# Expert entry and extra chunks of a two-layer trunk: samples' root and shifts early, ranks ahead of two tiles, row turns of extra chunks one step forward

## The chip, the cores and the metric

One core of one Trainium2 chip runs the whole step in one launch. The metric is the device time in microseconds (us), the median of the runs. All times below are in us unless marked ns.

## What is computed

A decoder trunk of two layers over 576 tokens of width 1024: 512 of one prompt and 64 of eight samples. Each layer is a token mixer (layer 0 a gated delta rule, layer 1 a complex diagonal state space model) followed by a mixture of experts, with an RMSNorm, shift and scale ahead of each. The change touches the experts only:

```
def hier_moe(h, w_rg, b_rg, w_re, b_re, w1, w3, w2):
    t = h.reshape(-1, D_MODEL)
    lg = (t @ w_rg + b_rg)                      # 4 groups
    g_idx = argmax(lg); p_group = softmax(lg)[g_idx]
    le = (t @ w_re + b_re)  of that group       # 4 experts of the group
    top_p, top_i = top_k(softmax(le), 2)
    top_p = top_p / sum(top_p) * p_group
    hid = silu(t @ w1[e]) * (t @ w3[e])         # 16 experts, width 256
    out = sum over the two chosen e of top_p * (hid @ w2[e])
```

## The kernel before

Tokens lie transposed (features on partitions) in `xT` and `hT`. Every engine has its own program, written by hand, and they meet at semaphores (`wait_ge`, `then_inc`); the order of lines is the order on each engine. `begin(name)` takes the next of four PSUM buffers and waits until its last user has been read.

**Entry of a layer's experts.** TensorE (`route`, L1166) takes the logits and the sum of squares of each token, which ScalarE has copied to `rt_rows` as rows, and turns them (`rt`, L1179: five products of two passes each). It then turns the tokens into rows, tile by tile (`token_rows_of`, L1172: `tm0` to `tm4`, four tiles of 128 tokens and one of 64), with the samples' sum of squares (`srt`, L1185: eight products over `zT`) behind the first tile. ScalarE (`rows_out`) takes the root of the tokens' sums (L1587) and that of the samples' sums (L1591), and copies each tile out of PSUM, scaled (L1600); SyncE stores each tile to `xs` (L550). GpSimd (`sample_shifts`, L2831) forms the samples' shifts less the prompt's (L2835), multiplies them by the samples' root (L2839) and adds them to the samples' columns of `hT` (L2840); `tm4` waits for that. VectorE (`moe`, L2381) turns logits into choices, one hot, up to a scan over tokens (L2407, `one_hots_ready`); TensorE counts ranks (`rk`, L1195 and L1196), in program order behind `tm4`; VectorE goes on from the ranks (L2417) to marks of slots (L2420), TensorE makes the table of slots (L1208, L1214), and VectorE writes the list of tokens `token_of` (L2437). GpSimd picks the rows of the first chunks from `xs` by that list (L2760) once all five tiles are stored.

**Expert loop.** A chunk is up to 128 tokens of one expert; there is one for each of the 16 experts, and extra ones where an expert has more than 128. A turn of two chunks on TensorE: hidden products (`hidden`, L1229, 64 of them), the eight transposes of the next chunk's rows (`turn_rows`, L1220), outputs (`outputs`, L1237). ScalarE takes silu (L1613), VectorE the product with it (L2477), the shift of the next chunk's turned rows (L2480) and the copy of the outputs (L2485); SyncE loads the next weights (L560 to L566) and stores the outputs to `ys` (L569). Ahead of the last turn the second slot table is made (`tkc`, `tkd`, list at L2510), which is used for extra chunks.

**Extra chunks.** Their number `n_over` is read from `over` by each engine (`value_load`: L1282 on TensorE, L579 on SyncE, L2516 on VectorE) after the last turn, and each chunk is under a test (`If`, L1285 on TensorE). SyncE loads the weights of the first two (`overflow_load`, L573, L581) behind the stores of the last two chunks. For each extra chunk TensorE waits for weights and rows, turns the rows, waits for VectorE's shift (L2522), runs the hidden products and the outputs; VectorE has waited for the stores of the last regular results (L2515) before the first of them, and copies each one's outputs (L2530). GpSimd stores these (L2786), and then gathers each token's two results (L2791).

Of the kernel before, what the change touches and what calls it, by code (L numbers as in the profile page):

```python
# [140 lines left out]
def trunk(nc, d, o, book):  # L141
    units = ring_units()
    unit_no = {u: n for n, u in enumerate(units)}
    with ExitStack() as ctx:
# [351 lines left out]
        def _(sp):  # L496
# [45 lines left out]
            def moe_loads(layer):  # L542
# [11 lines left out]
                def turn(i, last=False):  # L554
                    for j in range(2):
                        slots = [(first + 3 * j + x) % NSLOT for x in range(3)]
                        if not last:
# [9 lines left out]
                                slot_loaded[slots[2]], up(slot_loaded[slots[2]], by=16))  # L567
                        sp.wait_ge(yc_ready, i * 2 + (done + j + 1))
                        sp.dma_start(ys_chunks[i * 2 + j], yc[j]).then_inc(ys_stored[j], 16)  # L569
                        if last:  # L570
                            overflow_load(j, j)
# [237 lines left out]
        def _(pe):  # L809
# [356 lines left out]
            def route(layer, i):  # L1166
# [9 lines left out]
                pe.wait_ge(dve_drained, at(f"pads{layer}"))  # L1176
                ps = begin(f"rt{layer}")
# [4 lines left out]
                token_rows_of(*tiles[0])  # L1182
                ps = begin(f"srt{layer}")
                for k in range(KD):
                    mm = pe.matmul(ps[:, 0, 0:TS], ones[:, :], zT[:, k, SEQ:T], start=(k == 0), stop=(k == KD - 1))  # L1185
                mm.then_inc(acc_full, 1)
                for tile in tiles[1:4]:
                    token_rows_of(*tile)
                pe.wait_ge(pool_order, at(f"hs{i}"))
                token_rows_of(*tiles[4])  # L1190
# [6 lines left out]
                          skip_group_check=True).then_inc(acc_full, 1)  # L1197

# [42 lines left out]
            def moe(layer):  # L1241
# [10 lines left out]
                def turn(i, last=False):  # L1252
                    for j in range(2):
# [7 lines left out]
                        if not (last and j == 1):  # L1261
                            pe.wait_ge(xc_loaded[1 - j], i * 16 + (16 * (E // 2) * layer + 16 + 16 * j))
                            turn_rows(xc[1 - j], xt_acc).then_inc(xt_full, 1)
                        pe.wait_ge(slot_loaded[slots[2]], i * 16 + loaded[2])
# [11 lines left out]
                pe.wait_ge(dve_drained, at(f"read:tkd{layer}"))  # L1276
                turn(E // 2 - 1, last=True)
# [3 lines left out]
                pe.wait_ge(overflow_known, layer + 1)  # L1281
                n_over = pe.value_load(over[0:1, 8:9], min_val=0, max_val=NOVER)  # L1282
# [258 lines left out]
        def _(act):  # L1541
# [36 lines left out]
            def rows_out(layer):  # L1578

                act.wait_ge(acc_full, filled(f"rtf{layer}"))  # L1580
                if layer == 0:
# [3 lines left out]
                act.wait_ge(act_drained, now(act_drained))  # L1585
                act.wait_ge(acc_full, filled(f"rt{layer}"))
                act.activation(rtv["r5"], flatbuf(f"rt{layer}", 5, 32)[:, :, 20], ACT.Sqrt, bias=small[:, 0:1],  # L1587
                               scale=1.0 / D).then_inc(act_drained, up(act_drained, f"root{layer}"))
                act.wait_ge(act_drained, now(act_drained))
                act.wait_ge(acc_full, filled(f"srt{layer}"))  # L1590
                act.activation(rb[:, 0:TS], buf(f"srt{layer}")[:, 0, 0:TS], ACT.Sqrt, bias=small[:, 0:1],  # L1591
                               scale=1.0 / D).then_inc(act_drained, up(act_drained, f"read:srt{layer}"))
# [306 lines left out]
        def _(dve):  # L1899
# [481 lines left out]
            def moe(layer, i, m):  # L2381

                r = rtv
                if layer:
                    route_pads(layer)
                dve.wait_ge(act_drained, at(f"root{layer}"))
# [87 lines left out]
                def turn(i, first=False, last=False):  # L2474
                    for j in range(2):
                        dve.wait_ge(s1_ready, i * 2 + (done + j + 1))
                        tt(hid[j], s1[j], acc[:, H_ACC, 1, 0:2 * P], ALU.mult).then_inc(hid_ready, 1)  # L2477
                        if not (last and j == 1):
                            dve.wait_ge(xt_full, i * 2 + (done + j + 2))
                            tt(xcT[1 - j], xt_acc, shift, ALU.add).then_inc(xt_out, 1)  # L2480
                        dve.wait_ge(y_full, i * 2 + (done + j + 1))
# [30 lines left out]
                dve.wait_ge(dve_drained, now(dve_drained))  # L2512
                turn(E // 2 - 1, last=True)
                for s in ys_stored:
                    dve.wait_ge(s, 16 * (E // 2) * (layer + 1))  # L2515
# [444 lines left out]
```

## Time and profile before

| | us |
|---|---|
| median of 3 runs (1441.61 to 1446.44) | 1444.02 |
| the profiled execution's own time | 1441.24 |
| its span, first to last instruction | 1439.6 |
| TensorE busy, share of the span | 89% |
| VectorE, ScalarE, GpSimd busy | 43%, 18%, 12% |

A row of the timeline reads: start, duration, engine (PE is TensorE, DVE VectorE, ACT ScalarE, POOL GpSimd, SP SyncE; a "q" marks the engine's sequencer), line of the kernel, operation, tiles written and read, shapes, how many instructions of that group were merged; in brackets the engine's idle time before it and what ended that. A row of a window gives for each engine the busy time and the number of instructions, then the granted TensorE clock as a share of full speed (0.50 is 1.2 GHz, 1.00 is 2.4 GHz) and the traffic.

### The profile page before, as it was taken

To read this page: it belongs to the slowest core of one execution; us is meant where nothing else is said; L and a number is where in the kernel's file an instruction comes from. 1 tells how busy PE (TensorE), PEld (TensorE's weight loads), DVE (VectorE), ACT (ScalarE), POOL (GpSimd) and SP (SyncE) were. 2 spreads that over 40 slices of the span, in tenths; PEclk is the share of its full clock that TensorE was granted. 3 is DMA by queue.
4 is the path that set the end of the run, shared out by engine and by line. 5 is a ranking of instruction groups with operands and counts; after the bars stand their busy time and mean duration, and the time that the engine had idled before them with its cause. 6 is when DMAs were issued, how large, how long until landed. Compare 5 with 4: busy or idle time off the path is not lost. (4 is left out here: it accounts for less than half of the span.)

```text
span 1439.6 us, 23111 instructions
## 1 busy us (share of the span) xinstructions
PE 1284.7 (89%) x9534; PEld 1052.5 (73%) x9534; DVE 616.8 (43%) x1200; ACT 256.8 (18%) x358; POOL 170.6 (12%) x292
## 2 busy tenths in 40 slices
PE   5999999999988999789999569989999789999845
PEld 4777777788788867578887467877777578887634
DVE  3634444476623446532222189875121432222117
ACT  3412122243121300300000063201000300000003
POOL 0012112110000200136200210100000100000020
PEclk9899999999899889889999869969999789999986
DMA  8567557602122415469999362697321269999633
GB/s 344 210 249 293 215 225 293 263 25 63 45 46 68 154 42 171 168 239 347 398 367 342 140 249 64 118 191 209 139 86 59 97 242 353 342 352 348 257 116 141
DMA packets 109639, 290.40 MB, mean 202 GB/s; under 512 B 40369, under 2 KB 66737, under 8 KB 85745
## 3 DMA queue, kind: packets, MB, share of 16 engines
q1 hardware_dynamic: 101024, 256.68, 50.5%
q0 software_dynamic: 8528, 32.51, 6.4%
q8 instruction: 62, 1.02, 0.3%
q14 instruction: 25, 0.20, 0.0%
HBM read 243.23 MB, written 45.93 MB: 201 GB/s over the span
## 5 line engine op out<-in xcount | busy, mean ns | idle before, releaser
L834 PE MATMUL acc<-hT,ring 128*128 128x288 f32 x1280 | 322.0, 411 | 9.1 <-DVE hT L1929 7.7
L834 PEld LDWEIGHTS acc<-hT,ring 128*128 128x128 f32 x1280 | 242.9, 192 | 79.5 <-issue 14.3
L1229 PEld LDWEIGHTS acc<-zT,ring 128*128 128x128 f32 x2176 | 253.5, 195 | 24.2 <-issue 13.4
L1229 PE MATMUL acc<-zT,ring 128*128 128x128 f32 x2176 | 254.7, 279 | 9.4 <-DVE zT L2522 5.9
L1237 PE MATMUL acc<-ring,zT 128*128 128x512 f32 x272 | 124.9, 602 | 9.8 <-DVE zT L2477 6.1
L2477 DVE TENSOR_TENSOR zT<-zT,acc 128x256 f32<-128x256 f32 x32 | 13.5, 421 | 201.9 <-ACT zT L1613 201.9
L1237 PEld LDWEIGHTS acc<-ring,zT 128*128 128x128 f32 x272 | 48.9, 189 | 65.6 <-issue 63.2
L834 PE MATMUL acc<-yT,ring 128*128 128x288 f32 x384 | 94.3, 407 | 0.0
L834 PEld LDWEIGHTS acc<-yT,ring 128*128 128x128 f32 x384 | 72.6, 190 | 20.3 <-issue 0.5
L1613 ACT ACTIVATE zT<-acc 128x256 f32<-128x256 f32 x32 | 12.3, 383 | 387.9 <-PE acc L1229 387.9
L2485 DVE COPY yT<-acc 128x1024 f32<-128x1024 f32 x32 | 39.2, 1224 | 88.0 <-PE acc L1237 88.0
L2760 POOL DMA_INDIRECT yT<-xs,token_of x36 | 34.3, 953 | 324.0 <-PE acc L1220 270.3
L1512 PE MATMUL acc<-yT,ring 128*128 128x288 f32 x256 | 65.3, 416 | 0.9 <-DVE rb L1987 0.7
L2178 DVE TENSOR_SCALAR big<-yT,extra 128x512 f32<-128x512 f32 x24 | 11.9, 497 | 115.3 <-ACT yT L1717 111.7
L1512 PEld LDWEIGHTS acc<-yT,ring 128*128 128x128 f32 x256 | 49.3, 195 | 15.7 <-issue 2.2
L2180 DVE SCALAR_TENSOR_TENSOR big<-yT,extra,big 128x512 f32<-128x512 f32 x72 | 54.1, 752 | 2.6
L876 PE MATMUL acc<-ring,zT 128*32 128x128 f32 x1536 | 49.8, 283 | 3.7 <-DMA ring<-in_w_mod_mix 3.7
L2690 DVE TENSOR_TENSOR big<-acc,extra 128x576 f32<-128x576 f32 x8 | 6.1, 758 | 108.3 <-ACT extra L1885 108.2
L1301 PE MATMUL acc<-cst,big 128*128 128x128 f32 (+1 forms) x80 | 15.8, 365 | 38.4 <-DVE big L2543 38.4
L1220 PE MATMUL acc<-cst,yT 128*128 128x128 f32 x272 | 37.1, 282 | 13.9 <-DMA yT<-xs,token_of 13.2
L876 PEld LDWEIGHTS acc<-ring,zT 128*32 128x32 f32 x1536 | 42.1, 113 | 8.0 <-issue 2.8
L1301 PEld LDWEIGHTS acc<-cst,big 128*128 128x128 f32 (+1 forms) x80 | 13.1, 198 | 41.9 <-DVE big L2543 41.6
(462 smaller groups left out, 1597.3 us busy)
## 6 DMA issues: line engine op xcount, KB each, us to landing
ring<-in_w SPq DMA_DIRECT2D x102, 1024.0 KB, 8.2
ring<-in_w_mod_mix SPq DMA_DIRECT2D x24, 1024.0 KB, 10.9
ring<-in_w_mod_ffn SPq DMA_DIRECT2D x24, 1024.0 KB, 8.9
ring<-in_w_in SPq DMA_DIRECT2D x16, 1024.0 KB, 13.0
ys<-yT SPq DMA_DIRECT2D x32, 512.0 KB, 9.2
ring<-in_glu SPq DMA_DIRECT2D x8, 1024.0 KB, 7.4
ys<-S SPq DMA_DIRECT2D x2, 2048.0 KB, 21.6
big<-in_s SPq DMA_DIRECT2D x8, 512.0 KB, 5.0
```

What stands on the lines that cost most here:

```text
L834: mm = pe.matmul(ps[:, b, 0:HT], w[:, k, :], rhs[:, k, HT * b:HT * b + HT], start=(k == 0), stop=(k == KD - 1))
L876: mm = pe.matmul(ps[B * g:B * g + B, 0, 0:P], c32[:, 4 * kh + k, :], w[:, k, P * g:P * g + P], start=(kh == 0 and k == 0), stop=(kh == 1 a ...
L1220: mm = pe.transpose(xt[:, k, :], x[:, P * k:P * (k + 1)], cst[:, IDENT, :])
L1229: mm = pe.matmul(acc[:, H_ACC, x, P * f:P * (f + 1)], wv[:, f, k, :], xt[:, k, :], start=(k == 0), stop=(k == KD - 1), skip_group_check=True)
L1237: mm = pe.matmul(y[:, b, :], hd[:, P * f:P * (f + 1)], w2[:, D * f + 512 * b:D * f + 512 * (b + 1)], start=(f == 0), stop=(f == 1))
L1301: mm = pe.transpose(out[:, k, :], otok[t % 2][0:n, P * k:P * (k + 1)], cst[0:n, IDENT, 0:n])
L1512: mm = pe.matmul(ps[:, b, 0:HT], w[:, m % 2, k, :], yT[:, k, HT * b:HT * b + HT], start=(k == 0), stop=(k == KD - 1))
L1613: act.activation(s1[j], acc[:, H_ACC, 0, 0:2 * P], ACT.Silu).then_inc(s1_ready, 1)
L2180: step(stt(dst, raw[m % 2][:, j:j + SEQ], cw[:, m, j:j + 1], dst, ALU.mult, ALU.add))
L2477: tt(hid[j], s1[j], acc[:, H_ACC, 1, 0:2 * P], ALU.mult).then_inc(hid_ready, 1)
L2485: dve.tensor_copy(yc[j], acc[:, Y_ACC + j].rearrange("p b c -> p (b c)")).then_inc(yc_ready, 1)
L2760: pool.indirect_dma_start(xc[p], None, xs[0:T, :], bass.IndirectOffsetOnAxis(ap=tokens, axis=0)).then_inc(loaded, 16)
```

## The change

At the entry: the samples' sum of squares is taken as one product from the row that is already in `rt_rows`, ahead of the tokens' turns; ScalarE takes the samples' root first; GpSimd makes only the differences of the shifts, and VectorE multiplies and adds them; on TensorE the ranks stand behind three of the five tiles.

```diff
-                token_rows_of(*tiles[0])
-                ps = begin(f"srt{layer}")
-                for k in range(KD):
-                    mm = pe.matmul(ps[:, 0, 0:TS], ones[:, :], zT[:, k, SEQ:T], start=(k == 0), stop=(k == KD - 1))
-                mm.then_inc(acc_full, 1)
-                for tile in tiles[1:4]:
+                ps = begin(f"srt{layer}")                       # now ahead of rt
+                pe.matmul(ps[:, 0, 0:TS], bc(cst[:, MISC, 92], 1, P), rt_rows[:, SEQ:T], start=True, stop=True).then_inc(
+                    acc_full, 1)
...
+                for tile in tiles[0:3]:
                     token_rows_of(*tile)
-                pe.wait_ge(pool_order, at(f"hs{i}"))
-                token_rows_of(*tiles[4])
                 pe.wait_ge(one_hots_ready, 3 * layer + 1)
...
+                token_rows_of(*tiles[3])                        # behind the ranks
+                pe.wait_ge(dve_drained, at(f"hs{i}"))
+                token_rows_of(*tiles[4])
...
+                dve.wait_ge(pool_order, at(f"dsh{i}"))          # VectorE, ahead of the root's reciprocal
+                dve.wait_ge(act_drained, at(f"read:srt{layer}"))
+                shifts, inputs = rb[:, TS:T].rearrange("p (k n) -> p k n", k=KD), hT[:, :, SEQ:T]
+                step(tt(shifts, shifts, bc(rb[:, 0:TS], 1, KD), ALU.mult))
+                tt(inputs, inputs, shifts, ALU.add).then_inc(dve_drained, up(dve_drained, f"hs{i}"))
...
-                step(tt(shifts, shifts, bc(rb[:, 0:TS], 1, KD), ALU.mult))          # GpSimd
-                tt(inputs, inputs, shifts, ALU.add).then_inc(pool_order, up(pool_order, f"hs{i}"))
```

At the end of the experts: TensorE and VectorE read `n_over` ahead of the last turn; in its second chunk, and in each extra chunk, the rows of the next extra chunk are turned between hidden products and outputs, under a test, and shifted by VectorE there; SyncE issues the first two extra chunks' weights once the outputs are full, ahead of the store; VectorE waits for the store of a result just before the copy that overwrites it.

```diff
+                        if last:                                # SyncE
+                            sp.wait_ge(y_full, i * 2 + (done + j + 1))
+                            overflow_load(j, j)
                         sp.wait_ge(yc_ready, i * 2 + (done + j + 1))
                         sp.dma_start(ys_chunks[i * 2 + j], yc[j]).then_inc(ys_stored[j], 16)
-                        if last:
-                            overflow_load(j, j)
...
+                        else:                                   # TensorE, last turn, second chunk
+                            with pe.If(n_over > 0):
+                                pe.wait_ge(over_tokens[0][layer], 16)
+                                turn_rows(xc[0], xt_acc).then_inc(over_xt_full[layer], 1)
...
+                pe.wait_ge(overflow_known, layer + 1)
+                n_over = pe.value_load(over[0:1, 8:9], min_val=0, max_val=NOVER)
                 turn(E // 2 - 1, last=True)
...
                             pe.wait_ge(over_loaded[p][layer], i * 48 + 48)
-                            pe.wait_ge(over_tokens[p][layer], i * 16 + 16)
-                            turn_rows(xc[p], xt_acc).then_inc(over_xt_full[layer], 1)
                             pe.wait_ge(over_xt_out[layer], i * 2 + (p + 1))
                             hidden(w1, w3, xcT[p]).then_inc(over_h_full[layer], 1)
+                            with pe.If(n_over > i * 2 + (p + 1)):
+                                pe.wait_ge(over_tokens[1 - p][layer], i * 16 + (16 + 16 * p))
+                                turn_rows(xc[1 - p], xt_acc).then_inc(over_xt_full[layer], 1)
...
-                for s in ys_stored:                             # VectorE
-                    dve.wait_ge(s, 16 * (E // 2) * (layer + 1))
...
+                            if first:                           # VectorE, ahead of the copy of an extra result
+                                dve.wait_ge(ys_stored[p], 16 * (E // 2) * (layer + 1))
```

VectorE's shifts of the extra chunks move in the same way as the turns.

## Rows read from the trace of the kernel before

**Rows 1.** Timeline, entry of layer 0: products and tiles, roots, scan
```profile
590.33 1.61 PE L1179 MATMUL acc<-cst,extra 128*128 128x21 f32 x10 [0.82 <-ACT extra L1583]
...
592.04 0.26 ACT L1587 ACTIVATE extra<-acc,small 128x5 f32<-128x5 f32 x1 [1.76 <-PE acc L1179]
...
593.51 3.51 PE L1185 MATMUL acc<-zT,ones 128*128 128x64 f32 x16
...
596.82 5.89 PE L1172 MATMUL acc<-cst,hT 128*128 128x128 f32 x32
597.12 0.31 ACT L1591 ACTIVATE rb<-acc,small 128x64 f32<-128x64 f32 x1 [4.82 <-PE acc L1185]
...
597.29 0.36 DVE L2407 TENSOR_TENSOR_SCAN extra<-extra 128x96 f32<-128x96 f32 x1
...
601.94 2.25 ACT L1600 ACTIVATE big<-acc,extra 128x1024 f32<-128x1024 f32 x2 [0.28 <-PE acc L1172]
```

**Rows 2.** Timeline, entry of layer 0, on from the ranks
```profile
603.16 0.39 DVE L2417 TENSOR_TENSOR extra<-acc,extra 128x80 f32<-128x80 f32 x2 [2.92 <-PE acc L1196]
...
605.48 1.45 PE L1208 MATMUL acc<-zT,extra 128*32 128x128 f32 x20 [2.36 <-DVE zT L2420]
...
608.27 0.17 DVE L2437 CAST token_of<-acc 128x16 int32<-128x16 f32 x1
...
617.58 9.44 PE L1229 MATMUL acc<-zT,ring 128*128 128x128 f32 x64 [1.39 <-DVE zT L2458]
```

**Rows 3.** DMA issues, KB each, us to landing, in 604:606 and 1144:1146: last tile's store
```profile
xs<-big SPq DMA_DIRECT2D x1, 256.0 KB, 2.9
...
xs<-big SPq DMA_DIRECT2D x1, 256.0 KB, 4.6
```

**Rows 4.** Timeline, entry of layer 1: last tiles' copies, first pick
```profile
1140.90 3.40 ACT L1600 ACTIVATE big<-acc,extra 128x1024 f32<-128x1024 f32 x3 [0.59 <-PE acc L1172]
...
1149.68 1.02 POOL L2760 DMA_INDIRECT yT<-xs,token_of  x1 [9.12 <-DMA xs<-big]
```

**Rows 5.** Windows in layer 0's entry: length, busy (x), granted clock, DMA share, GB/s
```profile
591.10:601.30 10.20, 10.20 (x50) 10.20 (x50) 7.11 (x21) 3.57 (x5) 2.54 (x2) 0.50 0.18 72
601.40:608.20 6.80, 3.56 (x38) 2.45 (x36) 4.08 (x15) 5.84 (x9) 0.00 (x0) 1.00 0.67 236
608.20:621.90 13.70, 6.26 (x28) 5.89 (x29) 5.94 (x24) 0.03 (x1) 5.91 (x17) 0.50 0.35 115
```

**Rows 6.** Timeline, layer 1: last two chunks, then the two extra ones
```profile
1328.35 7.41 PE L1229 MATMUL acc<-zT,ring 128*128 128x128 f32 x64 [0.33 <-DVE token_of L2510]
...
1340.36 7.31 PE L1229 MATMUL acc<-zT,ring 128*128 128x128 f32 x64
...
1343.05 1.34 SPq L581 DMA_DIRECT2D ring<-in_w  x3
...
1348.76 3.67 PE L1237 MATMUL acc<-ring,zT 128*128 128x512 f32 x8 [1.09 <-DVE zT L2477]
...
1357.29 1.23 DVE L2522 TENSOR_TENSOR zT<-acc,modT 128x1024 f32<-128x1024 f32 x1 [3.60 <-DMA ys<-yT]
1358.57 9.30 PE L1229 MATMUL acc<-zT,ring 128*128 128x128 f32 x64 [4.37 <-DVE zT L2522]
...
1375.01 7.41 PE L1229 MATMUL acc<-zT,ring 128*128 128x128 f32 x64 [1.57 <-DVE zT L2522]
```

**Rows 7.** Line L581, six weight loads of extra chunks: time to landing
```profile
DMA to landing us min/median/max: 4.9/7.6/10.1
```

**Rows 8.** Lines L1282, L1283, and L1285 in 809:812: ns min/median/max, first and last start
```profile
L1282 PEldq TENSOR_LOAD <-over x2: 312/399/486, 809.1 to 1348.8; - x2
...
L1283 PEldq MOVE  x2: 29/29/29, 810.0 to 1349.6; - x2
...
L1285 PEldq COMPARE_BRANCH  x2: 358/1851/3344, 810.2 to 810.7; - x2
```

**Rows 9.** Timeline, end of layer 0: a sum over 128x512 on VectorE
```profile
844.95 0.69 DVE L2558 TENSOR_TENSOR xT<-xT,big 128x512 f32<-128x512 f32 x1
```

More of the change, by code:

```diff
@@ L1280, in moe @@
                     book["unit_read", first + 3 * E - 6 + j] = state["n"]
-                pe.wait_ge(overflow_known, layer + 1)
-                n_over = pe.value_load(over[0:1, 8:9], min_val=0, max_val=NOVER)
                 with pe.Fori(0, NOVER // 2) as i:
@@ L1585, in rows_out @@
                 act.wait_ge(act_drained, now(act_drained))
+                act.wait_ge(acc_full, filled(f"srt{layer}"))
+                act.activation(rb[:, 0:TS], buf(f"srt{layer}")[:, 0, 0:TS], ACT.Sqrt, bias=small[:, 0:1],
+                               scale=1.0 / D).then_inc(act_drained, up(act_drained, f"read:srt{layer}"))
+                act.wait_ge(act_drained, now(act_drained))
                 act.wait_ge(acc_full, filled(f"rt{layer}"))
@@ L1588, in rows_out @@
                                scale=1.0 / D).then_inc(act_drained, up(act_drained, f"root{layer}"))
[L1589 to L1592, printed above, removed]
                 act.wait_ge(act_drained, now(act_drained))
@@ L2480, in turn @@
                             tt(xcT[1 - j], xt_acc, shift, ALU.add).then_inc(xt_out, 1)
+                        else:
+                            with dve.If(n_over > 0):
+                                dve.wait_ge(over_xt_full[layer], 1)
+                                tt(xcT[0], xt_acc, shift, ALU.add).then_inc(over_xt_out[layer], 1)
                         dve.wait_ge(y_full, i * 2 + (done + j + 1))
@@ L2512, in moe @@
                 dve.wait_ge(dve_drained, now(dve_drained))
+                n_over = dve.value_load(over[0:1, 8:9], min_val=0, max_val=NOVER)
                 turn(E // 2 - 1, last=True)
-                for s in ys_stored:
-                    dve.wait_ge(s, 16 * (E // 2) * (layer + 1))
-                n_over = dve.value_load(over[0:1, 8:9], min_val=0, max_val=NOVER)
                 def overflow_turn(i, first=False):
@@ L2520, in overflow_turn @@
                         with dve.If(n_over > i * 2 + p):
-                            dve.wait_ge(over_xt_full[layer], i * 2 + (p + 1))
-                            tt(xcT[p], xt_acc, shift, ALU.add).then_inc(over_xt_out[layer], 1)
                             dve.wait_ge(over_s1_ready[layer], i * 2 + (p + 1))
@@ L2525, in overflow_turn @@
                             tt(hid[p], s1[p], acc[:, H_ACC, 1, 0:2 * P], ALU.mult).then_inc(over_hid_ready[layer], 1)
+                            with dve.If(n_over > i * 2 + (p + 1)):
+                                dve.wait_ge(over_xt_full[layer], i * 2 + (p + 2))
+                                tt(xcT[1 - p], xt_acc, shift, ALU.add).then_inc(over_xt_out[layer], 1)
                             dve.wait_ge(over_y_full[layer], i * 2 + (p + 1))
-                            if not first:
+                            if first:
+                                dve.wait_ge(ys_stored[p], 16 * (E // 2) * (layer + 1))
+                            else:
                                 dve.wait_ge(over_stored[layer], i * 32 + (16 * p - 16))
@@ L2834, in sample_shifts @@
                 shifts = rb[:, TS:T].rearrange("p (k b s) -> p k b s", k=KD, s=LS)
-                step(tt(shifts, bc(modT[:, m, 0:KD, 1:9], 3, LS), bc(bc(modT[:, m, 0:KD, 0], 2, NSEQ), 3, LS),
-                        ALU.subtract))
-                pool.wait_ge(act_drained, at(f"read:srt{i // 2}"))
-                shifts, inputs = rb[:, TS:T].rearrange("p (k n) -> p k n", k=KD), hT[:, :, SEQ:T]
-                step(tt(shifts, shifts, bc(rb[:, 0:TS], 1, KD), ALU.mult))
-                tt(inputs, inputs, shifts, ALU.add).then_inc(pool_order, up(pool_order, f"hs{i}"))
+                tt(shifts, bc(modT[:, m, 0:KD, 1:9], 3, LS), bc(bc(modT[:, m, 0:KD, 0], 2, NSEQ), 3, LS),
+                   ALU.subtract).then_inc(pool_order, up(pool_order, f"dsh{i}"))
                 pool.wait_ge(pool_order, now(pool_order))
```

## The prediction

> **What bounds the kernel now.** I read the page first: TensorE is by far the busiest engine, so a change pays where TensorE stands still, and such places are few. Three timelines show the ones that this change touches: the entry of the experts of layer 0 [rows 1, 2], the same entry of layer 1 [rows 4], and the end of layer 1's experts, where two extra chunks run [rows 6]. In layer 0 the tests on TensorE [rows 8] skip over the extra chunks: no product of one stands behind its experts.
>
> At the entry the reader is to see one queue. VectorE has its scan of the chosen experts ready at 597.65 (597.29 + 0.36), but the rank sums stand on TensorE behind all five row transposes, which end at 602.71, so VectorE goes on only at 603.16 [rows 1, 2]. Two things must be done before the first pick of tokens: VectorE's token list (608.27 + 0.17 = 608.44) and the last of the stores of token rows. In layer 0 the list comes last: the rows of the last store are out of ScalarE at 604.19 (601.94 + 2.25) and land 2.9 after the issue, at 607.1 [rows 1 to 3]. In layer 1 the store comes last: out of ScalarE at 1144.30, it takes 4.6, and the pick at 1149.68 is released by it [rows 3, 4]. So two chains run side by side here, 1.3 apart at most, and shortening one alone brings little.
>
> At the end of layer 1 the pitch from one chunk to the next is 12.01 (1328.35 to 1340.36). The first extra chunk starts only 18.21 after that, at 1358.57: VectorE shifts its rows at 1357.29, after a wait of 3.60 for the store of the last result. The second starts another 16.44 later, because its transposes and its shift stand after the first one's outputs [rows 6].
>
> **The end of layer 1.** The edit puts an extra chunk's eight transposes and its shift between the hidden products and the outputs of the chunk before, the place they have in the loop, and VectorE's wait for the stores goes to just before the copy that needs it. If nothing else is late, both extra chunks run at the loop's pitch: 1340.36 + 12.01 = 1352.37 and 1364.38 instead of 1358.57 and 1375.01. That is 10.63 less at the second one [rows 6], and what follows (its outputs, copy, store, gather) is unchanged. What is late next is the weights. SyncE now issues them after the outputs are full, ahead of the store. The last outputs are full at 1352.43 (1348.76 + 3.67), those before them a pitch earlier, near 1340.5; up to now the first weight went out at 1343.05 [rows 6]. Some 0.9 for reading and testing the count, as on TensorE [rows 8], gives first issues near 1341.4 and 1353.3 and third ones 1.0 later. The slowest landing took 10.1 [rows 7], so the weights are there by 1352.5 and 1364.4 at the latest: a stall of 0 to 0.2. I take 0. The store of the last result now lies behind 3 MB of weights on SyncE; VectorE's copy of the second chunk waits for it, but only near 1376, and GpSimd needs the first chunk's copy, near 1366, not sooner. That store costs nothing unless it lands later than that. TensorE's new wait, for an extra chunk's rows, stands ahead of the outputs; both chunks' rows are asked for at the list of 1328.35 and one chunk later, as in the loop, where no output is held up by it.
>
> **What this costs.** TensorE reads the number of extra chunks before the last pair of chunks, in both layers, behind its wait for the last slot table; its next instruction, the hidden product at 1328.35, waits for VectorE's list already [rows 6], so nothing hides the read. Before, it stood where matmuls were queued. From the read to the step behind it are 0.9 and 0.8 [rows 8]. The sum takes 0.9 in each layer: +1.8; the bounds are 0.3 (the read alone) and 1.1 each. VectorE's own read falls into its wait for the next hidden product. The new tests on TensorE come while it stands 1.09 idle ahead of the outputs [rows 6]; of the two tests behind layer 0's experts one took 0.36 and one 3.34 [rows 8]. I take 0, with 2.3 (3.34 less 1.09) as the other end for one in each layer. The Trainium skill, in "Runtime: NRT & Kernel Launch", section "Instruction fetch mechanics", says that a taken branch whose target is not in the pages held has to wait for a fetch; that speaks against this change and is the third rival. The same section prices a register load at about 200 ns; the row here has 312 to 486 ns, and by the page's figure alone the sum would be near -13.6.
>
> **The entry, layer 0.** Removed on TensorE: sixteen passes of the samples' sum, 3.51 [rows 1]. Added: one product from a row that holds the sum already, two passes of 0.16 by the row of ten (1.61), so +0.3 before the roots. VectorE gets two sums over 128x512 from GpSimd, 0.69 each [rows 9]; they start when the samples' root is ready. That is near 591.1: product, then a root of 0.31. They end at 592.6, when the tokens' root (592.30 now, 0.3 later then) is ready too [rows 1]. So VectorE's chain is late by 0.3 (bounds 0.2 and 0.6), and its scan ends at 597.95. GpSimd loses this work; nothing waits for GpSimd there until the first pick.
>
> TensorE now has three tiles ahead of the ranks. At the low clock (0.50 in 591.1 to 601.3 [rows 5]) a pass takes 0.22 (3.51 / 16 [rows 1]), a tile 1.76, so three tiles after 592.2 end near 597.5, before the scan. The ranks (four passes, 0.9, and 0.4 to reach VectorE) let VectorE go on at 599.2 instead of 603.16: 4.0 earlier. But the last two tiles, sixteen passes or 3.5, then run from 598.8 to 602.3, while the slot marks are ready at 605.48 - 4.0 = 601.5 [rows 2]. The slot table waits 0.8, and the token list comes 3.2 earlier, at 605.3. The other chain: the last tile is in PSUM at 602.7, ScalarE copies it in 1.12 (2.25 for two; it is free by then, since the samples' root at 597.12 no longer stands ahead of the copies [rows 1]), and the store takes 2.9 [rows 3]: 606.7. So the store comes last now, and the pick moves from 608.44 to 606.7: -1.7. Bounds: 0 and -3.2 (the list last).
>
> **The entry, layer 1.** The same steps from its own rows: VectorE's list comes some 3 earlier. The last tile is copied by 1144.3, as before [rows 4], but the first three stores left 3 earlier, and the queue that made 4.6 of the last one has run empty. With 2.9 [rows 3] it lands at 1147.2 instead of 1148.9: -1.7. Bounds: 0 (4.6 again) and -2.6.
>
> The first expert of a layer runs partly at the low clock: 9.44 for its hidden product against 7.31 later [rows 2, 6], with 0.50 granted until 621.9 [rows 5]. If the clock rises no earlier than now, half of what the entry gains is lost there: up to +0.9 a layer. I take 0.
>
> **The sum.** -10.6 - 1.7 - 1.7 + 1.8 = -12.2, against the profiled execution's 1441.24 (span 1439.6): 1429.0. The median of the three runs is 1444.02, 2.8 above that execution, so I predict 1444.02 - 12.2 = 1431.8.
>
> **Rivals.** (1) The entry gives nothing: the last store lands as late as now or the clock eats the gain. For it: layer 1's 4.6; against it: the stores before it leave earlier. -8.8: 1435.2. (2) The clock rises within the entry and the token list is last: -3.2 and -2.6 there. For it: the clock was up from 601.4 on [rows 5]. -14.6: 1429.4. (3) TensorE's new tests wait for code, one in each layer, as at 3.34: +4.6, so 1436.4. For it the one long test [rows 8]; against it that the new blocks are short, eight transposes each, and the test beside the long one took 0.36. (4) Slower: TensorE now pauses (some 0.5, and 0.9 in layer 1) before the ranks, and the clock that came back at 601.4 stays low into the expert loop. At half the clock a turn loses about 6.7 in the hidden product (64 passes at 0.22 instead of 7.31) and 3.7 in the outputs, 10.4 together. It decides from 12.2 / 2 = 6.1 a layer, 0.6 of a turn; one turn in each layer gives +20.8, 1452.6. Against it: TensorE is busy for only 6.26 of the 13.70 before 621.9, and the clock comes back within the first product all the same [rows 2, 5]. (5) The end doesn't move, because the weights or the store hold each extra chunk as before: -1.6, 1442.4. Against it: the landing times above.
>
> **How the numbers follow.** Forecast 0.68, rivals 0.13, 0.08, 0.06, 0.03 and 0.02. About 0.3% (4.3) is what a measurement of this kernel can tell from no change, so faster means below 1439.7. Forecast and rivals 1 to 3 lie there, save for a tail where several of their costs meet: 0.93 faster, 0.04 the same, 0.03 slower. The range goes down to rival 2 with the least cost of the reads (1428.2) and the runs' own spread, 1426.5, and up to rival 3 and a spread of that kind, 1437.5.
>
> **What would show it.** In the profile after: the two extra hidden products start 12.0 and 24.0 after the last regular one, with no wait for a store before the first; the weights land just ahead of them; in both layers some 0.9 of idle time before the last pair's first hidden product. At the entry: rank sums ahead of the fourth tile, VectorE's step after them some 4 earlier, and the pick released by the stores in both layers. The prediction is wrong if the second extra chunk starts more than 25 after the last regular one, or if either pick has not moved by 1.

## The result, and the profile after

The changed kernel took 1435.03 us (median of 7 runs, 1425.88 to 1437.09) beside 1441.61 for the kernel before (7 runs, 1438.91 to 1446.44): a ratio of 0.9938, 95% interval 0.9916 to 0.9961. By the ratio that is 8.9 less (5.6 to 12.1); the two medians lie 6.6 apart. A second comparison of the same two kernels (g1 below) gave 1430.30 beside 1442.59, ratio 0.9911 (0.9886 to 0.9936), 12.8 less (9.2 to 16.4). The forecast was 12.2 less, just outside the first interval and inside the second; its 1431.8 was counted from 1444.02, the median of the first three runs of the kernel before. The sum nearly held, but two of its terms did not: it is luck that their errors cancel.

Which terms these are is best seen by cutting each profiled execution into stretches, from the start times of five rows: the first product of a layer's entry (before: the turn of logits, after: the samples' sum), the first pick, the first hidden product, the first gather of results.

| stretch | before | after | after, again (g1) |
|---|---|---|---|
| up to layer 0's entry | 590.33 | 590.69 | 589.65 |
| A: entry to first pick, layer 0 | 18.98 | 15.34 | 15.36 |
| pick to first hidden product | 8.27 | 8.32 | 8.15 |
| B: first hidden product to first gather, layer 0 | 201.71 | 204.93 | 203.44 |
| C: first gather to layer 1's entry | 310.72 | 307.66 | 315.53 |
| D: entry to first pick, layer 1 | 19.67 | 15.96 | 17.07 |
| pick to first hidden product | 7.90 | 7.82 | 8.73 |
| E: first hidden product to first gather, layer 1 | 237.46 | 229.53 | 231.66 |
| from there to the end | 44.51 | 43.87 | 43.42 |
| span | 1439.6 | 1424.1 | 1433.0 |

The change touches A, B, D and E. C holds the rest of layer 0 and layer 1's mixer, where not a line is altered, and yet two executions of the same changed kernel differ there by 7.87. Without C, the first one is 12.4 shorter than before (15.5 - 3.1), the second 11.4 (6.6 + 4.8). So a single profile of this kernel has to be read by its stretches, not by its span.

**The entry of layer 0.** Timeline of the changed kernel; it answers to [rows 1, 2]:

```profile
590.69 0.43 PE L1179 MATMUL acc<-extra,cst 128*128 128x64 f32 x2 [0.83 <-ACT extra L1588]
...
592.52 5.36 PE L1173 MATMUL acc<-cst,hT 128*128 128x128 f32 x24
...
597.93 0.36 DVE L2417 TENSOR_TENSOR_SCAN extra<-extra 128x96 f32<-128x96 f32 x1
...
598.34 0.46 PE L1192 MATMUL acc<-extra,ones 128*128 128x96 f32 x2 [0.46 <-DVE extra L2417]
...
598.85 1.91 PE L1173 MATMUL acc<-cst,hT 128*128 128x128 f32 x16
599.05 0.39 DVE L2427 TENSOR_TENSOR extra<-acc,extra 128x80 f32<-128x80 f32 x2 [0.19 <-PE acc L1193]
...
599.99 2.26 ACT L1605 ACTIVATE big<-acc,extra 128x1024 f32<-128x1024 f32 x2 [0.89 <-PE acc L1173]
...
604.16 0.17 DVE L2447 CAST token_of<-acc 128x16 int32<-128x16 f32 x1
...
606.03 1.15 POOL L2775 DMA_INDIRECT yT<-xs,token_of  x1 [80.39 <-DMA xs<-big]
```

The reader is to see three things. The three tiles end at 597.88, just before the scan, and VectorE goes on from the ranks at 599.05, 4.1 earlier than in [rows 2]. The last two tiles take 1.91, not 3.5, because the clock is up by then. And the pick, at 606.03 instead of 609.31 (590.33 + 18.98), is released by the stores (`xs<-big`), no longer by the list, which is ready at 604.33. The last store is out of ScalarE at 602.25 and takes 2.9, so it lands near 605.2, where it landed at 607.1 before and the list was ready at 608.44. Windows of the same stretch, against [rows 5] (columns as there; a window's clock is the last figure but two):

```profile
591.50:598.40 6.90, 6.44 (x32) 6.04 (x31) 6.04 (x22) 2.96 (x5) 0.00 (x0) 0.51 0.22 87
598.40:605.20 6.80, 4.21 (x42) 2.97 (x42) 5.48 (x21) 5.77 (x8) 0.00 (x0) 1.00 0.72 260
605.20:618.90 13.70, 6.49 (x29) 6.12 (x30) 4.99 (x20) 0.55 (x2) 5.92 (x17) 0.50 0.35 116
```

The stretch at 1.2 GHz (0.50) is 6.8 to 6.9 long instead of the 10.20 of [rows 5]. In layer 1 the pick is released by a store again, as in [rows 4]. The first row below is ScalarE's copy of layer 1's last two tiles ([rows 4] has the last three in one row):

```profile
1136.95 2.26 ACT L1605 ACTIVATE big<-acc,extra 128x1024 f32<-128x1024 f32 x2 [1.11 <-PE acc L1173]
...
1142.90 1.00 POOL L2775 DMA_INDIRECT yT<-xs,token_of  x1 [118.32 <-DMA xs<-big]
```

Layer 1's last store, 4.6 in [rows 3], in this profile and in that of the same kernel again (g1; DMA issues, us to landing last):

```profile
xs<-big SPq DMA_DIRECT2D x1, 256.0 KB, 2.9
...
xs<-big SPq DMA_DIRECT2D x1, 256.0 KB, 4.0
```

**The read ahead of the last pair.** Timeline, the last list of each layer and the hidden product behind it; the second pair answers to the first line of [rows 6], 7.41 behind 0.33 of idle time:

```profile
785.35 0.17 DVE L2524 CAST token_of<-acc 128x8 int32<-128x8 f32 x1 [0.56 <-PE acc L1214]
...
786.89 10.26 PE L1229 MATMUL acc<-zT,ring 128*128 128x128 f32 x64 [1.65 <-issue]
...
1321.49 0.17 DVE L2524 CAST token_of<-acc 128x8 int32<-128x8 f32 x1 [0.56 <-PE acc L1214]
...
1322.54 8.76 PE L1229 MATMUL acc<-zT,ring 128*128 128x128 f32 x64 [1.16 <-DVE token_of L2524]
```

In the kernel before, layer 0 has the same idle time and the same product there as layer 1:

```profile
788.67 7.41 PE L1229 MATMUL acc<-zT,ring 128*128 128x128 f32 x64 [0.33 <-DVE token_of L2510]
```

So TensorE now stands idle 1.65 and 1.16 instead of 0.33, and then the product itself is longer, 10.26 and 8.76 instead of 7.41. The windows of layer 0's read show why:

```profile
784.80:786.90 2.10, 0.40 (x3) 0.34 (x3) 0.17 (x1) 0.00 (x0) 0.94 (x1) 0.81 1.12 211
786.90:792.00 5.10, 5.10 (x24) 5.10 (x25) 0.00 (x0) 0.00 (x0) 0.00 (x0) 0.50 0.88 346
```

TensorE is busy for 0.40 of 2.10, and behind that the clock stands at 1.2 GHz (0.50): in the first 5.10 of the product only some 24 of its 64 passes run. That gives 1.32 + 2.85 = 4.2 in layer 0 and 0.83 + 1.35 = 2.2 in layer 1, where the forecast had 0.9 each. (In layer 0, 1.0 of it is taken up again before the gather, so stretch B is 3.2 longer.) The read's own row, against [rows 8]:

```profile
L1282 PEldq TENSOR_LOAD <-over x2: 375/616/857, 785.5 to 1321.7; - x2
```

**The end of layer 1.** Timeline: the last regular hidden product, the weights and hidden products of the two extra chunks, the first gather; it answers to [rows 6]:

```profile
1335.82 7.31 PE L1229 MATMUL acc<-zT,ring 128*128 128x128 f32 x64
...
1336.85 1.29 SPq L582 DMA_DIRECT2D ring<-in_w  x3
...
1347.73 7.34 PE L1229 MATMUL acc<-zT,ring 128*128 128x128 f32 x64
...
1348.72 1.91 SPq L582 DMA_DIRECT2D ring<-in_w  x3
...
1360.23 7.41 PE L1229 MATMUL acc<-zT,ring 128*128 128x128 f32 x64 [0.47 <-DMA ring<-in_w]
...
1380.25 0.93 POOL L2806 DMA_INDIRECT big<-ys,row_of  x1 [4.15 <-issue]
```

The extra chunks start 11.91 and 24.41 behind the last regular one, where they started 18.21 and 34.65 behind it: 10.24 less at the second. No store holds the first; the second waits 0.47 for its weights. In the second profile of the same kernel (g1) that wait is longer:

```profile
1344.16 7.31 PE L1229 MATMUL acc<-zT,ring 128*128 128x128 f32 x64
...
1357.06 1.99 SPq L582 DMA_DIRECT2D ring<-in_w  x3
...
1369.55 7.41 PE L1229 MATMUL acc<-zT,ring 128*128 128x128 f32 x64 [1.31 <-DMA ring<-in_w]
```

There the second extra chunk starts 25.39 behind the last regular one.

### The profile page after: what moved, and what is told of

It reads as the page before. It is cut to its first block, busy times and chain, and to the rows that moved or that the text cites. A ratio compares the mean times of both kernels' runs of the same rounds, so it can differ in the third digit from the quotient of the medians.

```text
span 1424.1 us, 23059 instructions
## 1 busy us (share of the span) xinstructions
PE 1279.8 (90%) x9506; PEld 1047.2 (74%) x9506; DVE 615.5 (43%) x1204; ACT 256.8 (18%) x358; POOL 166.6 (12%) x288
## 4 chain that ended last, share of the span: by engine, by line
PE 50%; DVE 6%; DMA 5%; SPq 2%; ACT 2%; issue 2%; POOL 0%; POOLq 0%; DVEq 0%; ACTq 0%
PE acc L1229 17%; PE acc L835 11%; PE acc L1237 9%; PE acc L1517 5%; PE acc L1400 2%; PE acc L854 1%; DVE zT L2487 1%; SPq L761 1%; ACT zT L1618 1%; DMA big<-ys,row_of 1%; DMA s_y<-big 1%; DVE xT L2568 1%; SPq L753 1%; DMA s_lags<-rb 1%; DMA ring<-in_w 1%
## 5 line engine op out<-in xcount | busy, mean ns | idle before, releaser
L1722 ACT ACTIVATE yT<-acc 128x576 f32<-128x576 f32 x24 | 15.6, 651 | 155.7 <-PE acc L835 150.6
```

## The experiments

Each ratio is against the kernel before, with its 95% interval; the kernel before had a median of 1440.37 beside e1 to e4, 1440.35 beside f1 to f4 and 1442.59 beside g1 to g4. Where a difference is given in us, it is the ratio times that median.

| | ratio | A | B | C | D | E |
|---|---|---|---|---|---|---|
| before | 1 | 18.98 | 201.71 | 310.72 | 19.67 | 237.46 |
| e1, entry alone | 0.9938 (0.9915 to 0.9962) | 15.42 | 201.74 | 306.92 | 15.39 | 237.54 |
| f3, samples' root alone | 0.9938 (0.9921 to 0.9956) | 15.83 | 201.48 | 310.22 | 16.13 | 237.79 |
| f4, ranks alone | 1.0014 (0.9995 to 1.0032) | 18.05 | 201.16 | 317.55 | 19.04 | 239.31 |
| e2, extra chunks with the read | 0.9973 (0.9949 to 0.9997) | 18.98 | 203.95 | 313.78 | 19.61 | 230.05 |
| g2, extra chunks, read at the entry | 0.9920 (0.9895 to 0.9945) | 18.98 | 200.66 | 311.18 | 19.12 | 227.27 |
| e4, the read alone | 1.0043 (1.0022 to 1.0064) | 18.97 | 203.31 | 317.67 | 16.53 | 241.10 |
| g1, the change again | 0.9911 (0.9886 to 0.9936) | 15.36 | 203.44 | 315.53 | 17.07 | 231.66 |
| f1, the change, read covered | 0.9909 (0.9884 to 0.9934) | 15.41 | 201.62 | 306.28 | 15.96 | 227.97 |
| e3, the change, read at the entry | 0.9864 (0.9842 to 0.9887) | 15.34 | 200.44 | 308.68 | 16.88 | 227.61 |
| f2, e3 with earlier weights | 0.9863 (0.9843 to 0.9884) | 15.41 | 201.01 | 310.71 | 17.08 | 226.69 |
| g3, e3 with weights behind the store | 0.9903 (0.9871 to 0.9935) | 15.41 | 199.94 | 317.82 | 15.97 | 230.11 |
| g4, e3 with the old wait for stores | 0.9952 (0.9928 to 0.9975) | 15.39 | 200.34 | 317.72 | 15.96 | 235.72 |

**The two halves of the change.** Either half was put into the kernel before by itself: e1 has the entry's part of the diff, e2 the rest.

> Only the entry's edits; the extra chunks' code and the reads of their number stay as in the kernel before. Theory E (the clock rises inside the entry once the ranks stand ahead of two tiles, and the stores still come last): the first pick is 3.3 earlier in layer 0 and some 3.7 in layer 1, and the first hidden products start as much earlier; about -7, 1434.6 beside 1441.6. Rival (the prediction's sum, clock as before): -1.7 in each layer, -3.4, 1438.2. Neither expects a change at the end: first extra hidden product still some 18 behind the last regular one, the second 16.4 behind the first.

> Only the edits to the extra chunks, TensorE's read ahead of the last pair among them; the entry is as before. Theory R (the pause for the read also lets TensorE's clock fall, as in the changed kernel's trace: 1.3 idle and 2.85 in a longer hidden product in layer 0, 0.8 and 1.35 in layer 1): +4.2 +2.2 -10.2 = -3.8, 1437.8. Rival S (the read costs its idle time alone, the low clock behind it was chance): +1.3 +0.8 -10.2 = -8.1, 1433.5, with hidden products of 7.4 behind the read.

Measured: 1432.32 and 1436.06. The entry alone gives 8.9 less (5.5 to 12.2), nearer to theory E's 7 than to the forecast's 3.4, and its A and D are 3.6 and 4.3 shorter, with E as before. The extra chunks with the read give only 3.9 less (0.4 to 7.3): theory R's 3.8, while rival S's 8.1 lies outside. The two ratios multiply to 0.9911, which is g1's.

**The read.** e4 moves TensorE's read in the kernel before; e3 moves it in the changed kernel, to a place where TensorE waits for the layer's first rows:

```
                 pe.wait_ge(dve_drained, at(f"read:tkd{layer}"))
+                pe.wait_ge(overflow_known, layer + 1)                       # e4, in the kernel before
+                n_over = pe.value_load(over[0:1, 8:9], min_val=0, max_val=NOVER)
                 turn(E // 2 - 1, last=True)
...
+                pe.wait_ge(overflow_known, layer + 1)                       # e3, in the changed kernel
+                n_over = pe.value_load(over[0:1, 8:9], min_val=0, max_val=NOVER)
                 pe.wait_ge(xc_loaded[0], 16 * (E // 2) * layer + 16)
                 turn_rows(xc[0], xt_acc).then_inc(xt_full, 1)
```

> The kernel before with one thing moved: TensorE's read of the number of extra chunks ahead of the last pair. Theory R: in each layer 0.8 to 1.3 idle, then a stretch at granted clock 0.50 and a hidden product of 8.8 to 10.3 where it was 7.4: +6.4, 1448.0. Rival S: +2.1, 1443.7, and hidden products of 7.4.

> The changed kernel with one thing moved: TensorE reads the number of extra chunks ahead of the expert loop, where it stands idle for the first rows anyway, and not ahead of the last pair. Theory R: both pauses and the low clock behind them go, so the first hidden product of the last pair is back at 0.3 idle and 7.4 in both layers; 6.4 less than the changed kernel (1435.0), 1428.6. Rival S: 2.1 less, 1432.9. Third view (in layer 0 the gather waits for the last store and takes up what is won): layer 1's 2.2 alone, 1432.8, with layer 0's first gather where it was though the hidden products are 4 earlier.

Measured: 1446.54 for e4, 6.2 more (3.2 to 9.2), where theory R said 6.4 and rival S 2.1. For e3 1421.81: 19.6 less than before, that is 6.8 less than the change by its second comparison (the two intervals just touch) and 10.7 by its first. Timelines, hidden products behind the last list, of e4:

```profile
791.46 8.71 PE L1229 MATMUL acc<-zT,ring 128*128 128x128 f32 x64 [1.39 <-issue]
...
1337.14 8.93 PE L1229 MATMUL acc<-zT,ring 128*128 128x128 f32 x64 [1.12 <-DVE token_of L2510]
```

and of e3, with the second extra chunk's product below them:

```profile
783.86 7.41 PE L1229 MATMUL acc<-zT,ring 128*128 128x128 f32 x64 [0.33 <-DVE token_of L2524]
...
1317.08 7.41 PE L1229 MATMUL acc<-zT,ring 128*128 128x128 f32 x64 [0.33 <-DVE token_of L2524]
...
1354.05 7.41 PE L1229 MATMUL acc<-zT,ring 128*128 128x128 f32 x64 [1.12 <-DMA ring<-in_w]
```

The read alone lengthens the product in both layers, and without it there the product is as before. The third view, that layer 0's gather takes up what is won, falls: e3's stretch B is 200.44, 3.0 to 4.5 below the two profiles of the change. e3 also shows what is late next: 1.12 of waiting for the second extra chunk's weights.

Is it the pause, or the light work of the slot tables ahead of it? f1 keeps the read and puts work beside it:

```
                 pe.wait_ge(dve_drained, at(f"read:tkd{layer}"))
+                for k in range(8):
+                    pe.transpose(acc[:, H_ACC, 1, 0:P], cst[:, IDENT, :], cst[:, IDENT, :])
                 pe.wait_ge(overflow_known, layer + 1)
```

> The changed kernel with eight transposes of a constant (1.0 of TensorE time, into a PSUM region that the next hidden product overwrites; their result is used by nobody) issued just ahead of the read that stands before the last pair. The read itself stays. Theory P (the clock falls because TensorE stands still for the read): the transposes run during the read, the clock stays at 1.00 there and the hidden product is back at 7.4; what remains is some 1 of waiting in each layer: 4.4 less than the changed kernel (1435.0 in its own comparison, 1431.4 by its ratio to the kernel before here), 1427 to 1430.6. Rival L (it falls because of the light work before it, the two slot tables, read or no read): no gain, 1431 to 1435, hidden products of 8.8 to 10.3.

Measured: 1427.37, 13.1 less than before (9.5 to 16.7). The median lies in theory P's range, but the time settles nothing: the ratio is that of the change itself in g1 (0.9909 and 0.9911), and the six runs spread from 1420.54 to 1431.3. The profile decides. Timeline of f1, and a window of layer 0's read:

```profile
786.40 1.09 PE L1282 MATMUL acc<-cst 128*128 128x128 f32 x8 [0.33 <-DVE token_of L2526]
787.39 7.38 PE L1229 MATMUL acc<-zT,ring 128*128 128x128 f32 x64
...
1319.66 7.35 PE L1229 MATMUL acc<-zT,ring 128*128 128x128 f32 x64
```

```profile
787.40:794.70 7.30, 7.30 (x66) 7.30 (x66) 0.00 (x0) 0.00 (x0) 0.15 (x1) 1.00 0.74 282
```

The light work is the same, the read is the same, and with TensorE busy beside it the clock stays at 2.4 GHz: theory P. What is left of the read is the transposes' 1.0. A pause alone does not do it either: 1.09 of idle time ahead of the outputs, with full-speed products on both sides, costs no speed [rows 6]. So by the profiles it is the pause on top of the slot tables.

**The entry's two halves.** f3 takes the samples' sum and root and VectorE's two sums, and leaves the ranks behind all five tiles; f4 only moves the ranks:

```
-                for tile in tiles[1:4]:                      # f4, in the kernel before
+                for tile in tiles[1:3]:
                     token_rows_of(*tile)
-                pe.wait_ge(pool_order, at(f"hs{i}"))
-                token_rows_of(*tiles[4])
...
+                token_rows_of(*tiles[3])
+                pe.wait_ge(pool_order, at(f"hs{i}"))
+                token_rows_of(*tiles[4])
```

> The kernel before with only one half of the entry's edits: the samples' sum as one product ahead of the tokens' turns, their root first, the two sums on VectorE; the ranks stay behind all five tiles. Theory A (sixteen passes, 3.5, fewer ahead of everything move both the token list and the last store): list and store some 3 earlier in layer 0, store some 3 earlier in layer 1: -6, 1434.5, most of what the whole entry gave (-8). Theory B (both halves are needed, the ranks' place decides the list): -3, 1437.5.

> The kernel before with only the other half of the entry's edits: the rank sums stand behind three of the five tiles, the samples' sum stays sixteen passes. Theory A: the list comes some 2 earlier, but the last tile's store 0.5 to 0.9 later, and the store then decides: -0.8 in layer 0, +0.5 in layer 1, so -0.3, 1440.2. Theory B: -3, 1437.5. Where the clock rises earlier in the entry with the ranks in that place, that shows as a shorter stretch at 0.50 there than 10.2 in layer 0.

Measured: 1431.55 for f3, 8.9 less, the same ratio as the whole entry; 1441.11 for f4, no difference that the interval shows. Theory A holds against B, though its 6 for f3 is a little small (the interval is 6.3 to 11.4). The first pick of f3 is released by the list, and its stretch at 1.2 GHz is 6.8 long (a timeline's row and a window's):

```profile
605.47 1.15 POOL L2763 DMA_INDIRECT yT<-xs,token_of  x1 [80.89 <-DVE token_of L2440]
```

```profile
590.40:597.20 6.80, 6.80 (x34) 6.80 (x34) 5.87 (x21) 2.79 (x5) 0.00 (x0) 0.50 0.19 77
```

In f4 a store releases it, and the low stretch is as long as before:

```profile
607.14 1.15 POOL L2761 DMA_INDIRECT yT<-xs,token_of  x1 [8.19 <-DMA xs<-big]
```

```profile
589.90:600.10 10.20, 10.20 (x51) 10.20 (x51) 7.21 (x22) 3.62 (x5) 2.55 (x2) 0.50 0.19 74
```

So the clock rises earlier where the sixteen passes are gone, not where the ranks stand: the low stretch of layer 0's entry is 6.8 long in all nine profiles with the new sum, 10.2 in all five with the old one. Once the root is early the ranks' place is worth 0.4 in A (15.83 to 15.42); before that, 0.9. The differences in D are no larger than those between runs with the changed entry (15.39 to 17.08).

**The end without the read.** g2 is e2 with the read at the entry.

> Only the edits to the extra chunks, the entry as in the kernel before, and TensorE's read ahead of the expert loop (as in e3_read_at_entry). Theory: the extra chunks' gain without the cost of the read, -10.2, 1430.2 beside 1440.4; from layer 1's first hidden product to its first gather 227.6, where the kernel before has 237.5. Rival: part of what e3_read_at_entry won came from the entry's shorter stretch at the low clock, and the end alone gives -7 or less, 1433.4 or more.

Measured: 1429.88, 11.5 less (7.9 to 15.1), and E is 227.27 as expected. The extra chunks start at 12.34 and 24.27 behind the last regular one; the first waits 0.27 for its weights, the second for none.

**Weights and stores at the end.** Three variants of e3. f2 asks for two of an extra chunk's weights earlier, g3 puts all three behind the store again, g4 puts VectorE's wait for the stores back in its old place:

```
                         if last:                                            # f2, SyncE
+                            sp.wait_ge(h_full, i * 2 + (done + j + 1))
+                            overflow_load(j, j, part=(0, 1))
                             sp.wait_ge(y_full, i * 2 + (done + j + 1))
-                            overflow_load(j, j)
+                            overflow_load(j, j, part=(2,))
...
                 turn(E // 2 - 1, last=True)                                 # g4, VectorE
+                for s in ys_stored:
+                    dve.wait_ge(s, 16 * (E // 2) * (layer + 1))
```

> As e3_read_at_entry (1421.8), and in addition the first two weights of an extra chunk are asked for when the hidden products of the chunk before are full, as in the loop, and only the third with its outputs. Theory W (the second extra chunk waits for its weights, 1.1 in that run): the extra chunks follow at 11.9 each, no wait for weights, 1420.7. Rival: the last weight asked for decides and is still asked for with the outputs, or the loads only press on the result store and the rows: 0, 1421.8.

> As e3_read_at_entry (1421.8), with SyncE issuing an extra chunk's weights behind the store of the result again, as in the kernel before. Theory W: weights go out some 1.5 later and land some 1.5 later, so the first extra chunk waits about 1 and the second starts 1.4 later than in that run: 1423.2. Rival: the store in front frees the queue and the weights land in less time, no loss, 1421.8.

> As e3_read_at_entry (1421.8), with VectorE's wait for the stores of the last results back ahead of everything that it does for the extra chunks. Theory V (the store lies behind 3 MB of weights and lands 11 after its issue, at 1355.1 in that run, 6.4 after VectorE wants to go on): the first extra chunk's outputs and the second one's hidden products come some 5 later, 1427. Rival: with the turns moved the place of the wait no longer matters, 1421.8.

Measured: f2 1420.83 (0.9863, where e3 had 0.9864), so its gain of 0.9 in E cannot be told from nothing in the time; the wait for weights is gone. Timeline of f2, the two extra products:

```profile
1341.35 7.31 PE L1231 MATMUL acc<-zT,ring 128*128 128x128 f32 x64
...
1353.19 7.31 PE L1231 MATMUL acc<-zT,ring 128*128 128x128 f32 x64
```

g3 took 1430.31. Both extra products wait for weights:

```profile
1353.19 7.41 PE L1228 MATMUL acc<-zT,ring 128*128 128x128 f32 x64 [0.97 <-DMA ring<-in_w]
...
1366.85 7.41 PE L1228 MATMUL acc<-zT,ring 128*128 128x128 f32 x64 [1.57 <-DMA ring<-in_w]
```

The second starts 26.70 behind the last regular one, 1.7 later than e3's 25.03: theory W, a little over its 1.4. Its time is further from e3's than that (5.6 by the ratios, with intervals that overlap), and its C is the longest of the table; how much of the time is due to the weights stays open.

g4 took 1435.72, 12.7 more than e3 by the ratios. VectorE's wait and what stands behind it:

```profile
1354.85 0.47 SPq L572 DMA_DIRECT2D ys<-yT  x1
...
1365.51 0.15 DVE L2536 COPY token_now<-token_of 128x1 int32<-128x1 int32 x1 [13.26 <-DMA ys<-yT]
1366.05 5.15 PE L1237 MATMUL acc<-ring,zT 128*128 128x512 f32 x8 [7.01 <-DVE zT L2537]
1371.03 7.31 PE L1229 MATMUL acc<-zT,ring 128*128 128x128 f32 x64
```

The store goes out at 1354.85 behind three weights and releases VectorE 10.7 later; TensorE stands 7.01 idle, its outputs then run 5.15 instead of 3.70, and the second product starts 32.12 behind the last regular one, 7.1 later than in e3. Theory V's 5 had left out the slower outputs. E is 8.1 longer than e3's. The other 4.6 lies in no stretch that the edit touches; C is 9.0 longer in its profile, as in g3's. So the parts of the end need each other: with the weights ahead of the store, the store lands so late that the old wait would take back most of the gain.

**The change again.**

> The changed kernel itself, beside the others of this call. If the parts add up: the entry alone came to a ratio of 0.9938 and the extra chunks with the read to 0.9973, together 0.9911, 1427.6 beside 1440.4. Rival: the parts get in each other's way and the first comparison's median stands, 1435.0. In the profile the stretch from layer 0's first gather to layer 1's turns of logits (which the change doesn't touch) should differ from run to run by several us, and the read before the last pair should again be followed by hidden products of 8.8 to 10.3.

Measured: 1430.30, ratio 0.9911: the parts add up. The read is again followed by hidden products of 8.78 and 9.01. Window of layer 1's mixer in the two profiles of the same kernel, first the first one, then g1's:

```profile
940.00:1001.00 61.00, 56.55 (x595) 51.90 (x596) 43.52 (x99) 6.71 (x10) 0.00 (x0) 0.78 0.88 193
```

```profile
937.30:998.30 61.00, 56.22 (x566) 52.90 (x567) 44.23 (x102) 6.69 (x10) 0.13 (x1) 0.65 0.87 188
```

The granted clock is 0.78 in one and 0.65 in the other. 0.13 of 61 is 7.9 at full speed, about what their stretches C differ by.

## Why the prediction came out right

It said faster, by 12.2, within 1426.5 to 1437.5; the two comparisons say 8.9 and 12.8, with medians of 1435.03 and 1430.30. The total came out by luck as well as by reasoning. Step by step:

| term | forecast | profile (after less before) | by experiment |
|---|---|---|---|
| end of layer 1's extra chunks | -10.6 | -10.24 | g2: E -10.2 |
| TensorE's read, both layers | +1.8 | +4.2 and +2.2 at the read | e4: +6.2 (rows: +4.7) |
| entry, layer 0 | -1.7 | -3.64 (A) | e1: -3.56 (A) |
| entry, layer 1 | -1.7 | -3.71 (D) | e1: -4.28 (D) |

**The end** was right in mechanism and size: pitch 11.91 instead of 12.01, no store ahead of the first chunk. Too small was the stall, "0 to 0.2": the profile shows 0.47, and 0 to 1.3 in the other runs. The long waits go with slow issues: the three for the second extra chunk take 1.91 here and 1.99 in g1, more than the 1.34 of [rows 6]; in e2, f1 and g2 they take 1.28, and that chunk waits for no weights. It starts 24.41 behind the last regular one, inside the prediction's bound of 25; in g1's profile of the same kernel, at 25.39, it is past that bound, and the term is -9.3.

**The read** was right in its place and wrong in its price. The step that failed is "0.9 in each layer", with an upper bound of 1.1: it priced the instruction and not the clock. The mechanism was in the prediction, but only in its fourth rival, for the ranks at the entry: TensorE pauses and the clock falls. It was not asked of the other pause that the change adds. By the rows of four profiles (after, g1, e2, e4) the read costs 4.7 to 6.5 in the two layers, by e4's time 6.2 (3.2 to 9.2): about three times the term.

**The entry** was right in its order (ranks ahead of the fourth tile, VectorE 4.1 earlier, picks released by stores in both layers) and mis-sized by half; both terms lie beyond their bounds of -3.2 and -2.6. In layer 0 the step that failed is "at the low clock", taken from [rows 5] until 601.3, for the last two tiles: 3.5 forecast, 1.91 measured. The second rival had the clock's rise, but put the list last there; in fact the stores stay last. In layer 1 the step that failed is "copied by 1144.3, as before": that is 14.29 behind the entry's first product before and 12.27 after (1136.95 + 2.26, the entry at 1126.94), 2.0 earlier. The last store takes 2.9, as forecast, which gives the other 1.7. Layer 1's gain is less sure than layer 0's: in g1, where that store takes 4.0, D is 17.07. And e4, whose entry is that of before, has a D of 16.53; there the granted clock is 1.00 over the first ten microseconds of the entry, where the kernel before has 0.50. Windows of these ten, of the kernel before and of e4:

```profile
1130.01:1140.01 10.00, 10.00 (x48) 10.00 (x49) 6.54 (x21) 2.50 (x4) 1.99 (x2) 0.50 0.02 9
...
1140.24:1150.24 10.00, 8.36 (x70) 7.61 (x70) 7.38 (x23) 6.09 (x7) 2.54 (x2) 1.00 0.38 149
```

**The rivals.** The first (the entry gives nothing) and the fifth (the end doesn't move) fall by A, D and E. The third, new tests that wait for code, falls too. Rows of the two lines with the new tests of the changed kernel (ns, min/median/max):

```profile
L1265 PEldq COMPARE_BRANCH  x2: 77/146/216, 806.8 to 1341.0; - x2
```

```profile
L1294 PEldq COMPARE_BRANCH  x2: 73/146/220, 1352.9 to 1365.5; - x2
```

None is long. The one long test of [rows 8] behind layer 0's experts is still there, with 3.18 (L1289); what it waits for is not shown. The stall that the Trainium skill names for a taken branch ("Runtime: NRT & Kernel Launch", "Instruction fetch mechanics") is not seen in the new tests. The 200 ns that the same section of the Trainium skill gives for a register load is not what this case shows either: 375 and 857 ns by the row of L1282. The fourth rival's pauses ahead of the ranks (0.46 in layer 0) cost nothing at the entry; its mechanism decided elsewhere.

**Two errors of about the same size** made the sum: by the profile the entry gave 3.9 more than forecast (7.3 for 3.4) and the read took 4.6 more (6.4 for 1.8). A total that agrees is no proof of its terms; e1, e2 and e4 are what shows it.

**What stays open:** why the granted clock in layer 1's mixer differs so between runs. The Trainium skill ("TensorE: Matmul & The Clock Gate", "Part 1: The HAM clock gate") says that the gate acts on how busy TensorE has lately been, between two states, and that the point where it opens shifts from run to run for the same kernel. The two windows above agree with that. C runs from 310.72 to 317.67 in the five profiles with the old entry and from 306.28 to 317.82 in the nine with the new one; whether the change moves it is not shown.

## To carry to other kernels

A register read put in front of a TensorE product, behind light work, cost 4.7 to 6.5 here, where the idle time that it added was 1.9 to 2.4. So ask what the clock does behind such a read, and put it where TensorE is idle anyway or queued with work. e3 does that, one read moved by some lines, and with 1421.81 (0.9864) it lies below the change in both of its comparisons (0.9938 and 0.9911); f2 (1420.83) adds earlier weights at no measurable further gain. Where two chains end side by side, take work from what feeds both (sixteen passes here, f3) before reordering one of them (f4).

## What the runs showed of the chip

- A pause of 0.8 to 1.3 more on TensorE behind the slot tables brought its clock from 2.4 to 1.2 GHz and cost 1.3 to 2.85 more in the product behind it (after, g1, e2, e4); with 1.0 of transposes beside the same read the clock stayed up (f1).
- Shortening the work at the low clock by 3.5 also shortened the stretch at the low clock, from 10.2 to 6.8 (f3), so that the work behind it ran at double speed: a saving counted at the old clock was only half of it.
- A result store issued behind three weights of 1 MB landed some 10.7 after its issue (g4); issued ahead of them, the first of the two took 2.7 (g3).
- A stretch that no edit touches took 308 and 316 in two profiles of the same kernel, with a mean granted clock of 0.78 and 0.65 over 61 of it.
